# One more landing slot in the residual's memory, and two groups of turns moved into waits of TensorE

### What does this kernel compute?

```python
h = x + 0.5 * gf1 * swiglu(modulate(rmsnorm(x), sf1, cf1), w_ffn1_in, w_ffn1_out)
u = modulate(rmsnorm(h), sm, cm)
q_a, kv_a, k_pe, glu_in, gate_logits = split(u @ w_in)
a_out = mla(q_a, kv_a, k_pe, cache) @ w_attn_out
b_out = conv_branch(glu_in, state_conv) @ w_conv_out
g_a, g_b = split(gate_logits)
h = h + gm * ((sigmoid(g_a) * a_out + sigmoid(g_b) * b_out) @ w_out)
y = h + 0.5 * gf2 * swiglu(modulate(rmsnorm(h), sf2, cf2), w_ffn2_in, w_ffn2_out)
```

### What was edited?

The 33 own columns of `h` are copied by GpSimd to `hown`, in the memory of `rinv`, once the normalisation for `u` has read `h`; the memory of `h` then becomes a landing slot (`rows_slot`) for chunks from `lat` on. Later users of `rinv` write to a free part of `rs`. The turn of `gf2` goes from behind up1 to ahead of the turns of the merge, that of `h2` from ahead of up1 to behind the row sums of `h2`, and their copies on ScalarE move along, into banks 0 and 5 in place of 7.

```diff
+        (hown,) = over(room["rinv"], ("hown", [P, KT, ROWS]))
+        inv = rs[:, 64:64 + ROWS]
...
+        rows_slot = len(ring)
+        ring.append(sb("ring_rows", [P, SLOT], at=room["h"][0]))
...
+        free.append((HALVES + 2, rows_slot, (hown_done, 1)))
...
-                f[1] != late_slot or n >= names.index(("lat", 0)))]
+                f[1] not in (late_slot, rows_slot) or n >= names.index(("lat", 0)))]
... GpSimd
             pool.wait_ge(*last_left[keys_slot])
+            pool.wait_ge(un_done, 2 * (KT + 1))
+            g.tensor_copy(hown[:, :, :], h[:, :, O0:O0 + ROWS]).then_inc(hown_done, 1)
             g.memset(kvn[:, :], 0.0)
... ScalarE
+            act.wait_ge(written, 16 * 7)
+            act.wait_ge(rowsT_ps, 1)
+            f(gf2t[:, :], PS[:, 0, :], ACT.Copy).then_inc(rowsT_sb, 1)
             act.wait_ge(wo_ps, 1)
...
             f(rs[:, 0:ROWS], PS[:, 0, 0:ROWS], ACT.Sqrt, bias=epsc[:, :], scale=1.0 / D).then_inc(h2_root, 1)
+            act.wait_ge(rowsT_ps, 2)
+            f(h2t[:, :], PS[:, 5, :], ACT.Copy).then_inc(rowsT_sb, 1)
...
-                if b == 1:
-                    for n, t in enumerate((h2t, gf2t)):
-                        act.wait_ge(rowsT_ps, n + 1)
-                        f(t[:, :], PS[:, 7, :], ACT.Copy).then_inc(rowsT_sb, 1)
... VectorE
+            own.wait()
+            dve.sem_inc(gf2_done, 1)
...
+                dve.wait_ge(hown_done, 1)
...
-                v.tensor_tensor(hc, hc, pairs(h[:, :, O0:O0 + ROWS])[:, :, half], ALU.add).then_inc(h2_done, 1)
+                v.tensor_tensor(hc, hc, pairs(hown)[:, :, half], ALU.add).then_inc(h2_done, 1)
... TensorE
             strips("ao", 3, lambda kt: oT[:, kt, :])
+            def rows_turned(t, bank):
+                for i in range(4):
+                    i_ = tr(PS[:, bank, P * i:P * i + P], t[:, 2 * i:2 * i + 2, :].rearrange("p s r -> p (s r)"), ident)
+                i_.then_inc(rowsT_ps, 1)
...
+            pe.wait_ge(gf2_done, 1)
+            rows_turned(gf2, 0)
             for e in range(2):
                 pe.wait_ge(mrg_done, e + 1)
...
             merge_turned(1)
+            pe.wait_ge(rowsT_sb, 1)
...
             i_.then_inc(h2_ps, 1)
+            rows_turned(h2, 5)
             pe.wait_ge(u2_done, 1)
...
                 pe.wait_ge(fa_done, b + 1)
+                if b == 0:
+                    pe.wait_ge(rowsT_sb, 2)
...
-                if b == 1:
-                    rows_turned(h2)
                 strips(f"up{b}", 2 + 2 * (b % 2), u2_rows, w)
-                if b == 1:
-                    pe.wait_ge(rowsT_sb, 1)
-                    rows_turned(gf2)
```

More of the change, by code:

```diff
@@ L383, in decoder_layer @@
             sem, ["mod_done", "sil_done", "prod_done", "ah_done", "al_done", "res_done"])
-        kT_late = sem("kT_late")
+        kT_late, hown_done, gf2_done = sem("kT_late"), sem("hown_done"), sem("gf2_done")
         kT_ps, kTH_done, kTL_done, kn_ps, nsq_done, nsum_done, kr_sq, krT_ps, krT_sb, rk_sum, rk_root = map(
@@ L422, in decoder_layer @@
         ring += [sb(f"ring_long{e}", [P, SLOT], at=LONG + 4 * SLOT * (1 + e)) for e in range(3)]
-        ring_in += [sem("ring_keys_in"), sem("ring_early_in"), sem("ring_late_in"), *[sem(f"ring_long{e}_in") for e in range(3)]]
+        rows_slot = len(ring)
+        ring.append(sb("ring_rows", [P, SLOT], at=room["h"][0]))
+        ring_in += [sem("ring_keys_in"), sem("ring_early_in"), sem("ring_late_in"), *[sem(f"ring_long{e}_in") for e in range(3)],
+                    sem("ring_rows_in")]
         names = [c[:2] for c in STREAM]
@@ L1212, in _ @@
             dve.wait_ge(ysd_done, 1)
-            own.done(v.reciprocal(rinv[:, 0:ROWS], rs[:, 0:ROWS]))
+            own.done(v.reciprocal(inv, rs[:, 0:ROWS]))
             own.wait()
-            v.tensor_tensor(y[:, :, :], y[:, :, :], rinv[:, 0:ROWS].unsqueeze(1).to_broadcast([P, KT, ROWS]), ALU.mult
+            v.tensor_tensor(y[:, :, :], y[:, :, :], inv.unsqueeze(1).to_broadcast([P, KT, ROWS]), ALU.mult
                             ).then_inc(yn_done, 1)
@@ L1320, in _ @@
             dve.wait_ge(h2_root, 1)
-            own.done(v.reciprocal(rinv[:, 0:ROWS], rs[:, 0:ROWS]))
+            own.done(v.reciprocal(inv, rs[:, 0:ROWS]))
             own.wait()
-            own.done(v.tensor_tensor(ut, ut, rinv[:, 0:ROWS].unsqueeze(1).to_broadcast([P, KT, ROWS]), ALU.mult))
+            own.done(v.tensor_tensor(ut, ut, inv.unsqueeze(1).to_broadcast([P, KT, ROWS]), ALU.mult))
             own.wait()
```

### What did one profiled run look like?

How to read it: one execution, slowest core, us unless ns; L and a number is a source line. 1 busy time by engine, 2 the same in 40 slices (tenths; PEclk the granted TensorE clock), 3 DMA queues, 4 the chain that set the end, 5 groups by cost and what they waited for, 6 DMA issues and landing times.

```text
span 483.8 us, 7707 instructions; the slowest of 8 cores (479.2 to 483.8 us)
## 1 busy us (share of the span) xinstructions
PE 449.1 (93%) x3210; PEld 319.0 (66%) x3210; DVE 271.1 (56%) x472; ACT 173.4 (36%) x283; POOL 36.2 (7%) x53
## 2 busy tenths in 40 slices
PE   0999999999999999999999999999699797899994
PEld 0766789999999999999999944343464344233321
DVE  2334798899886757988978550459745222100001
ACT  4445587644443334444434342123354102201000
POOL 3021000000000000000001400083100000000000
PEclk9999999999999999999999999999999899899999
DMA  7999999999999798798889998999999599999994
GB/s 190 335 343 345 347 347 331 314 345 337 331 305 347 238 318 287 240 316 312 291 259 316 327 348 304 300 332 337 345 347 335 194 303 328 353 335 347 344 350 170
DMA packets 23776, 151.12 MB, mean 312 GB/s; under 512 B 3789, under 2 KB 4334, under 8 KB 7486
## 3 DMA queue, kind: packets, MB, share of 16 engines
q1 hardware_dynamic: 22728, 147.79, 90.9%
q0 software_dynamic: 512, 2.36, 1.6%
q10 hardware_dynamic: 502, 0.49, 0.4%
HBM read 150.33 MB, written 0.42 MB: 312 GB/s over the span
## 4 chain that ended last, share of the span: by engine, by line
PE 75%; DVE 10%; DMA 8%; ACT 4%; issue 2%; ACTq 1%; DVEq 0%
PE PS L1346 15%; PE PS L1347 14%; PE PS L1348 14%; PE PS L1491 13%; DMA ring<-in_ffn_out 6%; PE PS L1371 4%; PE PS L1481 2%; DMA kv<-in_cache_kv,index 2%; PE PS L1714 1%; DVE wL L973 1%; PE PS L1478 1%; PE PS L1623 1%; DVE wL L911 1%; PE PS L1599 1%; PE PS L1660 1%
## 5 line engine op out<-in xcount | busy, mean ns | idle before, releaser
L1346 PE MATMUL PS<-uH,wH 128*128 128x258 f32 x352 | 101.2, 288 | 0.3 <-DVE wL L973 0.2
L1347 PE MATMUL PS<-uL,wH 128*128 128x258 f32 x352 | 99.5, 283 | 0.0
L1348 PE MATMUL PS<-uH,wL 128*128 128x258 f32 x352 | 99.1, 281 | 0.0
L1346 PEld LDWEIGHTS PS<-uH,wH 128*128 128x128 f32 x352 | 66.2, 188 | 5.2 <-issue 4.1
L1347 PEld LDWEIGHTS PS<-uL,wH 128*128 128x128 f32 x352 | 66.7, 189 | 0.0
L1348 PEld LDWEIGHTS PS<-uH,wL 128*128 128x128 f32 x352 | 66.3, 188 | 0.0
L669 ACT ACTIVATE wH<-ring 128x1024 fp32r<-128x1024 f32 x44 | 46.5, 1057 | 42.7 <-PE PS L1348 42.7
L973 DVE TENSOR_TENSOR wL<-ring,wH 128x1024 fp32r<-128x1024 f32 x44 | 54.5, 1239 | 10.7 <-ACT wH L669 9.9
L1491 PE MATMUL PS<-ring,u 128*64 128x512 f32 (+1 forms) x240 | 51.5, 579 | 2.1 <-DVE u L1325 2.1
L1346 PE MATMUL PS<-aH,wH 128*128 128x258 f32 x176 | 50.1, 285 | 0.1
L1348 PE MATMUL PS<-aH,wL 128*128 128x258 f32 x176 | 49.8, 283 | 0.0
(11 more groups left out here) (339 smaller groups left out, 670.4 us busy)
## 6 DMA issues: line engine op xcount, KB each, us to landing
ring<-in_ffn_out SPq DMA_DIRECT2D x15, 1024.0 KB, 12.4
ring<-in_ada SPq DMA_DIRECT2D x13, 1024.0 KB, 14.3
ring<-in_ffn_in SPq DMA_DIRECT2D x13, 1024.0 KB, 11.0
ring_long<-in_ada SPq DMA_DIRECT2D x9, 1024.0 KB, 9.0
ring_long<-in_ffn_in SPq DMA_DIRECT2D x7, 1024.0 KB, 12.4
ring<-in_up SPq DMA_DIRECT2D x7, 1024.0 KB, 13.4
ring<-in_ada_dve SPq DMA_DIRECT2D x6, 1024.0 KB, 9.0
ring<-in_gate SPq DMA_DIRECT2D x6, 1024.0 KB, 12.5
```

Of the source, the lines that this page charges most:

```text
L1346: mm(dst, a[0], b[0], start=start, stop=False)
L1347: mm(dst, a[0], b[1], start=False, stop=False)
L1348: return mm(dst, a[1], b[0], start=False, stop=stop)
```

### How long did it take before?

| what | value |
|---|---|
| median of 3 runs | 486.6 us |
| profiled execution, its own time | 485.67 us |
| its span, slowest core (of 479.2 to 483.8) | 483.8 us |
| TensorE busy | 449.1 us (93%) |
| VectorE, ScalarE, GpSimd busy | 271.1, 173.4, 36.2 us |
| DMA moved, mean rate | 151.12 MB, 312 GB/s |
| chain that ended last: PE, DVE, DMA, ACT | 75%, 10%, 8%, 4% |
| last matmuls of ffn2_out begin | 475.88 us |

### Did it help?

Faster: a run takes 0.53% less time than it did.

The changed kernel takes 483.33 us (median of 30 runs) against 486.02 us for the kernel before (30 runs): the ratio is 0.9947, with a 95% interval of 0.9935 to 0.9959. That is 2.6 us or 0.53% less. Three of the 30 runs of the changed kernel were slow ones (506 to 537 us, with a lower granted clock on one die); the ratio is taken over the others, the medians over all runs.

What follows compares the result with a forecast made beforehand. The prediction took the stream of weights to bound the end: 486.6 us minus 3.0 us for one chunk sent earlier, with next to nothing from the turns and the copies in slack, gives 483.6 us, range 481.6 to 486.0.

Steps and rivals of the forecast that it cites:

- The stream of weights bounds the end, not TensorE.: Last stage: TensorE waits 1.40 and 1.07 us for ffn2_out chunks; the weights come late from a gap after gate0.
- not 3.8: End of TensorE: two waits of 1.40 and 1.07 us plus 1.32 us of turns, 3.8 us earlier if it alone counted.
- One chunk of up0 goes out behind gate0, ahead of the long wait.: DMA queue, silent after gate0 until 384.77 us: the added slot sends 1.05 MB earlier, 3.0 us at 347 GB/s.
- The moved turns fit into waits and bring next to nothing.: TensorE: two groups of turns, 0.66 us each, go into waits of 0.98 us (before the merge's turns) and 2.12 us (before gate0).
- The copy of 33 columns on GpSimd and the two evictions on ScalarE stand in slack.: GpSimd and ScalarE: no cost expected; the opposing case, a copy delaying the attention about 1 us, gave 487.6 us.
- The gain is 3.0 us.: End of the weight stream: one chunk sent earlier ends it 3.0 us sooner, 486.6 to 483.6 us, 0.6% faster.
- the gap of 5.3 us: DMA slice from 375 to 387 us: 194 GB/s against 347 loses 5.3 us of transfer, room for the 3.0 us chunk.
- the 0.5% named as the likeliest outcome: Whole kernel: faster by over 0.5% had chance 0.62, within 0.5% 0.32, slower by over 0.5% 0.06.

### Why the prediction held, and what it left out

The main cause of the 0.53% is one chunk of 1 MB that the added slot lets out ahead of the DMA queue's long wait for the cached latents. With the slot alone, the turns in their old place, the kernel took 482.95 us against 485.42 us, a ratio of 0.9946, as much as the whole change (0.9947). With the slot open only behind that wait it took 485.1 us (0.9995), and with the slot taken back ahead of it 485.41 us (1.0).

Point by point:

- *The stream of weights bounds the end, not TensorE.* Shown. When TensorE was relieved of 1.3 us without the slot, the kernel took 485.2 us (1.0007, 0.9991 to 1.0023), and TensorE's waits for ffn2_out chunks grew from 3.45 to 4.68 us in the mean of the eight cores. The prediction counted two such waits on core 3 (1.40 and 1.07 us) and missed a third:

```profile
469.54 1.94 PE L1772 MATMUL PS<-ring,aT 128*64 128x512 f32 x8 [0.51 <-DMA ring<-in_ffn_out]
```

With it TensorE alone could have ended 4.3 us earlier and not 3.8, which makes the same argument stronger.

- *One chunk of up0 goes out behind gate0, ahead of the long wait.* Shown: up0 starts at 367.58 us (core 7) where it started at 384.77 (core 3) before, and now its second chunk stands in the long wait (12.8 us) where its first one did (13.8 us). On the core that was slowest before, the loss of transfer between 381 and 387 us falls from 5.0 to 1.3 us.
- *The moved turns fit into waits and bring next to nothing.* Shown: with the turns moved and no slot the kernel took 485.2 us (1.0007), with the slot and the turns in their old place 482.95 us (0.9946). The waits they went into shrank from 0.98 to 0.40 us and from 2.12 to 1.66 us.
- *The copy of 33 columns on GpSimd and the two evictions on ScalarE stand in slack.* The traces agree. The copy takes 0.40 us, and the queue has the slot at 286.66 us, where the next chunk waits until 295.79. The attention is not later for it: TensorE's first matmul behind the cached latents starts at 382.5 us in the mean of the eight cores, against 383.3 before. The evictions take 0.59 us each, and TensorE's waits beside them, 0.48 us for ScalarE's copy of the merge and 1.33 us for VectorE's row sums, are what they were before.
- *The gain is 3.0 us.* Measured: 0.53%, 2.6 us, with an interval of 2.0 to 3.2 us (0.41% to 0.65% of 486.0). The mechanism was right, and 3.0 lies inside the interval, but the step left something out: the gap of 5.3 us was read from the slowest core as if all cores had it. They don't, and the mean core gains less than a chunk. Over the executions behind the ratio 0.9946 (25 of the kernel before and 5 with the slot alone) the mean of the eight spans falls by 1.9 us, from 481.1 to 479.2, the slowest core's by 2.3, from 483.3 to 481.0, and that of the core that ends first by 1.0, from 478.7 to 477.7. So that one chunk's 3.0 us came so close is in part luck. So is it that 0.53% lies beyond the 0.5% named as the likeliest outcome: the interval reaches to both sides of it.

The time at which the cores reach the end of the attention's matmuls over the cached latents, each counted from its own start, differs by 3.6 us (before) and 4.7 us (after) in one execution, and before the change the late cores were also the last to end. The table has the start of TensorE's next matmul (on `ol`, the attention's sum over the latents), the rate of the DMA around the gap and the span of each core, in the profiled executions of the two kernels:

| core | 0 | 1 | 2 | 3 | 4 | 5 | 6 | 7 |
|---|---|---|---|---|---|---|---|---|
| before: matmul at, us | 381.6 | 381.9 | 384.2 | 385.2 | 381.7 | 384.2 | 383.0 | 384.6 |
| before: GB/s, 371 to 387 us | 343 | 330 | 289 | 228 | 361 | 255 | 331 | 271 |
| before: span, us | 479.2 | 480.9 | 481.3 | 483.8 | 480.4 | 483.2 | 480.2 | 483.0 |
| after: matmul at, us | 380.1 | 383.5 | 381.4 | 384.0 | 384.8 | 384.7 | 380.7 | 381.2 |
| after: GB/s, 371 to 387 us | 350 | 326 | 343 | 311 | 319 | 310 | 332 | 330 |
| after: span, us | 477.0 | 479.0 | 479.4 | 479.5 | 480.6 | 479.5 | 479.5 | 481.3 |

Before, the four cores that come later than 384 us have 228 to 289 GB/s in that stretch and a mean span of 482.8 us, the other four 330 to 361 GB/s and 480.2 us. After, the four late cores (383.5 us and later) are at 479.7 us in the mean, the early ones at 479.3. The late cores gain 3.2 us, the early ones 0.9, and the metric is the slowest: before it was a late core (483.8 us), after it is an early one (481.3 us), which had less of a gap to fill. That the measured 2.6 us fall short of 3.0 for this reason is argued from one execution of each kernel, not shown by a run; the interval allows 3.0 as well.

That the stream does not make up a gap later fits the slices of 12 us from about 400 to 470 us on the slowest core of each kernel, which stand at 328 to 353 GB/s with the gap and without it. The Trainium skill, "HBM Reference", section "Specifications (TRN2)", states that with both cores of a pair streaming each gets about 358 GB/s; the trace agrees in these slices, none of which is above 353. Short stretches go above it, as core 4 of the kernel before ran at 410 and 418 GB/s from 384 to 390 us; whether its neighbour paused at that moment, the trace does not show, as each core's times count from its own start.

### What carries over to other kernels?

Where a stream of transfers bounds the end, look for the wait in which its queue runs dry. Here a slot was worth what it let out ahead of that wait; neither an earlier lead that was given back before it (ratio 1.0) nor a slot that joined behind it (0.9995) counted. Work taken off the engine that waits for the stream came back as longer waits (1.2 of 1.3 us). Read such a gap on every core: on a kernel timed by its slowest core, filling the late cores' gap gains only until another core is the slowest.

### What did the runs show that I had not expected?

The slot also fills a second dip. From 290 to 315 us the mean rate over the eight cores rises from 315 to 340 GB/s with the change, and to 339 GB/s in the kernel whose added slot is taken back ahead of wo; that kernel took 485.41 us, a ratio of 1.0. That is some 0.6 MB per core more in 25 us, without an effect on the time that shows.

The lateness of the slowest core before has two parts. TensorE's timeline of the kernel before, core 0 and then core 3, matmuls over the cached latents:

```profile
378.41 0.40 PE L1666 MATMUL PS<-lsum,ones 128*128 128x16 f32 x2 [1.65 <-DVE lsum L1268]
378.74 1.93 PE L1670 MATMUL PS<-kv,Pr 128*32 128x256 f32 x32
380.49 0.59 PE L1670 MATMUL PS<-kvn,Pr 128*32 128x256 f32 x2
```

```profile
381.07 0.40 PE L1666 MATMUL PS<-lsum,ones 128*128 128x16 f32 x2 [1.65 <-DVE lsum L1268]
381.39 2.54 PE L1670 MATMUL PS<-kv,Pr 128*32 128x256 f32 x32
383.68 1.06 PE L1670 MATMUL PS<-kvn,Pr 128*32 128x256 f32 x2
```

Core 3 comes 2.7 us late to this place (it waited 3.82 us for ScalarE at 343.43 us, core 0 0.15 us at 340.78), and then the same matmuls take 1.0 us longer. The granted clock there is 0.76 from 381 to 384 us and 0.50 from 384 to 387, the second of which is 1.2 GHz instead of 2.4 GHz, after TensorE was busy for only 1.42 of the 3 us from 378 to 381. Core 0 waited just as long ahead of its matmuls, was busy for 1.47 of the 3 us from 375.3 to 378.3, and kept the full clock. Why some cores fall behind at 340 us in one execution and others in the next stays open.
